# Transformer block with sparse attention and routed experts: the residual added where the shared expert's product is read, normalisations in two passes

**Profile.** One profiled execution on the slowest core, in us unless ns is written; L12 is line 12 of the kernel. 1 busy time (PEld: TensorE's weight loads), 2 busy tenths in 40 slices (PEclk: granted clock), 3 DMA queues, 4 the chain that ended last, 5 costly groups with the idle time before them and its releaser, 6 DMA issues.

```text
span 2341.9 us, 30877 instructions
## 1 busy us (share of the span) xinstructions
PE 2108.9 (90%) x9070; PEld 1451.0 (62%) x9071; DVE 1619.3 (69%) x2606; ACT 931.7 (40%) x1441; POOL 396.7 (17%) x421
## 2 busy tenths in 40 slices
PE   7978998896889999978899999999999999994997
PEld 4533444344666777744477778888888777783443
DVE  7588999796444555524667786767666777877995
ACT  2211112212233444411157675666555666661111
POOL 0000144341000000000011111111111111113662
PEclk9988999996788999988889999999999999997999
DMA  4201110004222222054269897878776998978772
GB/s 179 99 0 36 36 36 14 23 0 175 90 90 90 91 90 91 8 189 155 90 221 353 311 340 261 313 276 293 293 256 237 326 346 290 344 266 313 262 272 86
DMA packets 92382, 423.92 MB, mean 181 GB/s; under 512 B 17424, under 2 KB 18576, under 8 KB 66832
## 3 DMA queue, kind: packets, MB, share of 16 engines
q1 hardware_dynamic: 53856, 301.24, 35.3%
q0 software_dynamic: 23472, 67.14, 8.9%
q10 hardware_dynamic: 14976, 54.53, 5.7%
HBM read 374.10 MB, written 100.66 MB: 203 GB/s over the span
## 4 chain that ended last, share of the span: by engine, by line
PE 66%; DVE 20%; DMA 6%; issue 4%; ACT 3%; POOL 1%; POOLq 0%; SPq 0%; ACTq 0%; DVEq 0%
PE logit L1214 20%; PE logit L1226 10%; PE acc L985 9%; DVE at L1416 5%; PE logit L1162 5%; DVE at L1415 5%; PE turn L961 4%; PE acc L1064 4%; PE turn L1111 3%; DVE acc L1766 3%; PE logit L1041 3%; PE logit L1080 2%; DMA raw_up<-in_w_exp_up 2%; DMA y_slots<-at 2%; PE logit L1016 1%
## 5 line engine op out<-in xcount | busy, mean ns | idle before, releaser
L985 PE MATMUL acc<-at,at 128*128 128x512 f32 (+1 forms) x1024 | 411.8, 558 | 0.0
L1572 DVE TENSOR_TENSOR lo_up<-raw_up,hi_up 128x1024 fp32r<-128x1024 f32 x256 | 296.5, 1220 | 103.3 <-ACT hi_up L804 103.3
L985 PEld LDWEIGHTS acc<-at,at 128*128 128x128 f32 x1024 | 184.1, 192 | 203.3 <-issue 203.3
L804 ACT ACTIVATE hi_up<-raw_up 128x1024 fp32r<-128x1024 f32 x256 | 249.9, 1048 | 54.4 <-DMA raw_up<-in_w_exp_up 27.4
L755 ACT ACTIVATE at<-turn 128x512 f32<-128x512 f32 (+4 forms) x232 | 122.3, 534 | 282.7 <-PE turn L961 263.1
L1214 PE MATMUL logit<-hi_up,xT_hi 128*128 128x512 f32 x768 | 204.4, 409 | 25.2 <-issue 24.3
L1214 PE MATMUL logit<-hi_up,xT_lo 128*128 128x512 f32 x768 | 195.3, 396 | 0.0
L1214 PE MATMUL logit<-lo_up,xT_hi 128*128 128x512 f32 x768 | 191.0, 391 | 0.0
L961 PE MATMUL turn<-at,at 128*128 128x128 f32 x792 | 137.4, 301 | 56.5 <-DVE at L1323 17.5
L679 POOL COPY at<-idx_all 128x1 uint32 (+1 forms) x99 | 46.2, 467 | 832.4 <-PE turn L1111 721.2
L785 ACT ACTIVATE at<-acc 128x512 f32<-128x512 f32 x64 | 35.3, 551 | 355.8 <-PE acc L985 355.8
(11 more groups left out here) (223 smaller groups left out, 3414.4 us busy)
## 6 DMA issues: line engine op xcount, KB each, us to landing
raw_up<-in_w_exp_gate SPq DMA_DIRECT2D x64, 1024.0 KB, 8.8
raw_up<-in_w_exp_up SPq DMA_DIRECT2D x64, 1024.0 KB, 10.9
raw_dn<-in_w_exp_down SPq DMA_DIRECT2D x64, 1024.0 KB, 7.9
y_slots<-at ACTq DMA_DIRECT2D x104, 512.0 KB
at<-in_w_in SPq DMA_DIRECT2D x7, 2048.0 KB, 7.8
at<-in_x SPq DMA_DIRECT2D x8, 512.0 KB, 8.0
h_emb<-at SPq DMA_DIRECT2D x8, 512.0 KB, 2.6
at<-in_w_o SPq DMA_DIRECT2D x1, 4096.0 KB, 12.9
```

Source lines behind the costliest of these rows:

```text
L804: act.activation(hi[:, h], raw_w[:, h], ACT.Copy).then_inc(hi_rdy, 1)
L985: m = pe.matmul(pa[u % 2][:, 0:n], hT[:, k, t * P:(t + 1) * P], w_sl[g % 2][:, k, 0:n], start=(k == 0), stop=(k == KC - 1))
L1572: dve.tensor_tensor(lo[:, h], raw_w[:, h], hi[:, h], ALU.subtract).then_inc(done, 1)
```

**Old kernel.**

| | us |
|---|---|
| median of 3 runs | 2341.77 (2339.07 to 2343.95) |
| the profiled execution's own time | 2343.56 |
| its span in the profile | 2341.9 |
| TensorE busy | 2108.9 (90%) |
| VectorE busy | 1619.3 (69%) |
| ScalarE busy | 931.7 (40%) |
| GpSimd busy | 396.7 (17%) |
| mean granted TensorE clock | 0.94 |

**Computes.**

```python
h = layer_norm(x, ln_emb_g, ln_emb_b)
proj = h @ w_in                               # queries, keys, values of two head groups, and an indexer
out_a = dsa_mixer(...)                        # 8 heads over the 256 keys that the indexer picks per query
out_b = diff_mixer(...)                       # 4 heads of differential attention
h = layer_norm(alpha * h + concat(out_a, out_b) @ w_o, ln1_g, ln1_b)
# moe: 64 experts of width 256, 8 chosen per token, and one shared expert
routed = sum over the 8 chosen e of gate[e] * ((silu(h @ wg[e]) * (h @ wu[e])) @ wd[e])
shared = (silu(h @ w_sh_gate) * (h @ w_sh_up)) @ w_sh_down
h = layer_norm(alpha * h + routed + shared, ln2_g, ln2_b)
gate = sigmoid(h @ w_ple_gate + b_ple_gate)
out = h + gate * (p @ w_ple_proj)
```

**Change tried.** In the shared expert's phase the rows of `h_mix` are loaded into three buffers of their own (`xs`) instead of one, which must now stay until the block's product is read, and the pass that reads the product out of PSUM writes `alpha * row + product` instead of a copy. VectorE reads blocks 0 to 6 so. The last block is still copied by ScalarE. The tail loads that sum alone in place of two arrays; only for the last tile is `h_mix` loaded too and added. A gather of GpSimd no longer waits for the last turned shared rows. Every layer normalisation is computed as `(x - mean) * g`, and then, after the wait for the rsqrt, `* rstd + b`: two passes with one scalar per row and two tensors, in place of one with two scalars and two with two tensors.

```diff
@@ buffers
+        xs = [at(47184 + 1024 * i, D, name="shared_rows") for i in range(3)]
...
-        ysh = [at(o, D, name="ysh") for o in (2048, 3072, 30720)]
+        h_last = at(2048, D, name="h_last")
...
+        def rows_loaded(t):
+            return 32 * (t // 3 + 1) + (16 if t == NT - 1 else 0)
@@ sync engine
             def shared_rows(b):
-                if b:
-                    sp.wait_ge(t_rdy, turned_at["xT", b - 1])
-                sp.dma_start(xg[0], h1_d[b * P:(b + 1) * P, :]).then_inc(xs_got, 16)
+                if b >= 3:
+                    sp.wait_ge(y_out, b - 2)
+                sp.dma_start(xs[b % 3], h1_d[b * P:(b + 1) * P, :]).then_inc(xs_got[b % 3], 16)
...
-                    for dst, src in ((acc[t % 3], h1_d[ts, :]), (ysh[t % 3], y_d[ts, :]), (pt_sb[t % 3], p_t[t])):
-                        sp.dma_start(dst, src).then_inc(row_in[t % 3], 16)
+                    sp.dma_start(acc[t % 3], y_d[ts, :]).then_inc(row_in[t % 3], 16)
+                    sp.dma_start(pt_sb[t % 3], p_t[t]).then_inc(row_in[t % 3], 16)
+                    if t == NT - 1:
+                        sp.dma_start(h_last, h1_d[ts, :]).then_inc(row_in[t % 3], 16)
@@ GpSimd
             gather(1, idx_all[:, 0:1], 1)
-            pool.wait_ge(t_rdy, turned_at["xT", SHB - 1])
             gather(0, idx_all[:, 1:2], 2)
@@ TensorE
             def shared_turn(b):
-                pe.wait_ge(xs_got, 16 * (b + 1))
+                pe.wait_ge(xs_got[b % 3], 16 * (b // 3 + 1))
                 for c in range(2):
-                    turn([xg_v[0][:, 4 * c + j, :] for j in range(4)], ident)
+                    turn([xs_v[b % 3][:, 4 * c + j, :] for j in range(4)], ident)
@@ VectorE
             def norm_scale(src, dst, g, slot):
+                link(dve.scalar_tensor_tensor(dst, src, mv[:, 0:1], g, ALU.subtract, ALU.mult))
+
+            def norm_shift(dst, b, slot, done):
                 dve.wait_ge(rstd_rdy, n_var[0])
-                link(dve.tensor_scalar(dst, src, mv[:, 0:1], rs[:, slot, :], ALU.subtract, ALU.mult))
-                link(dve.tensor_tensor(dst, dst, g, ALU.mult))
+                dve.scalar_tensor_tensor(dst, dst, rs[:, slot, :], b, ALU.mult, ALU.add).then_inc(done, 1)
 
             def layer_norm(src, dst, g, b, slot, done):
                 norm_stats(src, slot)
                 norm_scale(src, dst, g, slot)
-                dve.tensor_tensor(dst, dst, b, ALU.add).then_inc(done, 1)
+                norm_shift(dst, b, slot, done)
...
-                dve.tensor_copy(y_sb, lg[1][:, :]).then_inc(y_out, 1)
+                dve.scalar_tensor_tensor(y_sb, xs[g % 3], ALPHA, lg[1][:, :], ALU.mult, ALU.add).then_inc(y_out, 1)
...
                     if t and k == MIX_AT + 1:
                         norm_scale(h1, h1, g1, 0)
-                        dve.tensor_tensor(h1, h1, b1, ALU.add).then_inc(h1_rdy, 1)
+                        norm_shift(h1, b1, 0, h1_rdy)
...
             for t in range(NT):
                 a = acc[t % 3]
-                dve.wait_ge(row_in[t % 3], 48 * (t // 3 + 1))
-                link(dve.scalar_tensor_tensor(a, a, ALPHA, ysh[t % 3], ALU.mult, ALU.add))
+                dve.wait_ge(row_in[t % 3], rows_loaded(t))
+                if t == NT - 1:
+                    link(dve.scalar_tensor_tensor(a, h_last, ALPHA, a, ALU.mult, ALU.add))
```

More of the change, by code:

```diff
@@ L184, in build @@
         xg_v = [v.rearrange("p (q k) -> p k q", k=KC) for v in xg]
+        xs_v = [v.rearrange("p (q k) -> p k q", k=KC) for v in xs]
         hid_v = hid.rearrange("p (q j) -> p j q", j=2)
@@ L307, in build @@
         sh_in = sem("shared_weights_in")
-        xs_got = sem("shared_rows_in")
+        xs_got = [sem(f"shared_rows_in{i}") for i in range(3)]
         ru_in = [sem(f"gate_up_in{i}") for i in range(3)]
@@ L1272, in _ @@
             for t in range(NT):
-                pe.wait_ge(row_in[t % 3], 48 * (t // 3 + 1))
+                pe.wait_ge(row_in[t % 3], rows_loaded(t))
                 turn2([pt_sb[t % 3][:, j * P:(j + 1) * P] for j in range(2)])
```

**Effect.** Run time went down by 0.9%.

| | before | after |
|---|---|---|
| median, us | 2342.86 (4 runs, 2339.07 to 2345.77) | 2321.70 (4 runs, 2320.18 to 2322.37) |
| ratio | | 0.991 (95% interval 0.9893 to 0.9927) |
| span of the profiled execution, us | 2341.9 | 2320.7 |
| TensorE / VectorE busy, us | 2108.9 / 1619.3 | 2106.8 / 1593.7 |

The kernel is 21.2 us faster, by the medians and by the two spans alike. These rows are of the timeline of the tail after the change (start us, busy us, engine, line, operation); they answer to the earlier trace rows.

The account below looks back on a forecast made before the run. The prediction took VectorE's chain to pace the tail until TensorE takes over, with gathers bounding its first tile. Gains of 14 (tail), 2.5 (start) and 3.5 us (attention) sum to 20 us, giving 2322 us, range 2313 to 2330.

Parts of the forecast that it names:

- The tail changes its limit: Tail: pace passes from VectorE (21.8 us per tile) to TensorE (some 19.5), about 2.3 us per tile over five tiles.
- The working behind the 14 us: Tail: VectorE alone needs about 19.1 us per tile; about 10 us from the pace, plus the first tile's gain.
- The routed experts: Routed experts' stretch: put at 975 us and untouched by the change.
- The first tile bound by gathers: Tail's first tile: three 0.5 MB loads fall out, 3.7 us, of which VectorE uses 3.3, plus 1.5 us of normalisation.
- A normalisation 1.5 us shorter: Tail: two passes of about 1.24 us, the first covering the rsqrt, replace 3.9 us, so 1.5 us go per tile.
- a danger for the rsqrt and the gathers: Tail, slower case: VectorE passes hold back GpSimd's rsqrt and gather descriptors, gathers pace; about 2347 us, slower 0.02.
- The start: Start: two embedding normalisations ahead of the first matmul get shorter, 2.5 us gained.
- Attention: Attention stage: a tensor_scalar of 0.73 us leaves the chain in most of seven tiles, 3.5 us gained.
- The shared expert's phase: Shared expert's phase: a copy out of PSUM becomes a pass of the same length, with no gain or loss put down.

**Why the prediction was right, and where its terms were not.**

The forecast was 2322 us, and 2321.7 us were measured. The main cause of the gain is the tail, where VectorE's passes set the pace and TensorE waited for them: in the traces it takes 201.3 us in place of 216.1, 14.8 of the 21.2 us. The second is the attention stage: with its normalisations alone put back to three passes the kernel took 2330.83 us, 9.1 us more. Some 3 to 6 us of what the two give are lost elsewhere.

- **The tail changes its limit (predicted a period of 19.5 us, 14 us in all): right.** VectorE's chain had a period of 21.8 us. The two-pass normalisations alone brought it to 20.8 us (tail 8.7 us shorter), the residual added early alone to 20.55 us (9.9 us shorter), and both together to 19.55 us, while TensorE's work per tile takes 19.47 us and no longer waits. With one more VectorE pass of 1.3 us per tile left out, TensorE's period stayed 19.47 us and the kernel at 2322.74 us. The two separate gains would add up to 18.6 us, but 14.8 came. Over TensorE's last six steps from tile to tile, the part above 19.47 us each was 9.4 us before; the normalisations alone took off 5.5 and the residual alone 5.1, and both together could take off no more than the 9.4, which is 1.2 us of the difference. Another 1.5 us is the last tile's 32 matmuls, which went from 15.52 to 14.00 us with either part alone, and 0.9 us is the first tile's, which differ from trace to trace (15.5 to 16.5 us).
- **The working behind the 14 us had small errors that did not matter.** VectorE's own need was put at 19.1 us per tile, and its period is 19.55 us, so the two engines are level, where VectorE was expected to have 0.4 us per tile to spare. 2.3 us over five tiles is 11.5 us and not about 10; in the trace before it is four tiles that are 21.8 us long, and the tail behind its first tile's start gained 10.5 us. Three loads of 0.52 MB at 401 GB/s are 3.9 us and not 3.7. The routed experts, put down at 975 us and as untouched, take 950 us in both traces.
- **The first tile bound by gathers (predicted 3.3 us, and 1.5 us of its normalisation): right for the first part.** Before, VectorE waited 2.2 us for gathered rows between its additions; afterwards the eight additions run as one block of 10.53 us. With the pass that fell out that is 3.4 us. From VectorE's first pass of the tile to TensorE's first transposes of it 4.3 us were gained, of 4.8 predicted.
- **A normalisation 1.5 us shorter, as its first pass covers GpSimd's rsqrt: missed, it is 1.0 us.** The rsqrt of 0.56 us takes 1.54 us beside a VectorE pass with two tensors in SBUF, and ends only after that pass. The Trainium skill, "SBUF — State Buffer", section "Who interferes with whom", says that a VectorE instruction with two SBUF inputs contends with a GpSimd instruction that reads SBUF. The trace agrees: 0.42 us lie between the end of the pass and the end of the rsqrt. The prediction named this block as a danger for the rsqrt and the gathers, but did not put it into its own term. In the tail it used up VectorE's margin and cost no time, as TensorE paced.
- **The start (predicted 2.5 us): mis-sized.** The transposes ahead of the first projection come 2.0 us earlier (17.37 against 19.40 us), 1.0 us for each of two normalisations. But the 32 matmuls behind them take 10.57 us in place of 9.37: their early part runs at half rate until about 23 us in both traces. 0.8 us are left by 58 us. The step that failed took an earlier start as a gain at full rate. By the first output product even these are gone: it came at 599.6 us in place of 597.8. The trace before may be the lucky one: the four traces with two-pass normalisations at the start have 599.4 to 600.2 us, but the one other with three passes has 601.8. This stays open.
- **Attention (predicted 3.5 us, as a pass of 0.73 us that leaves the chain in most of seven tiles): the mechanism was right and the size was off.** The pass does leave the wait of TensorE, in all seven tiles, 5.1 us together. But at two of these points, the fourth and the sixth tile, TensorE's matmuls ran at half rate for some microseconds behind the longer wait, and behind the shorter they did not, so that each gave 2.3 us. From the first output product to the seventh tile's router product it took 401 us in each of three traces with three passes, and 389 to 395 us in three with two. The Trainium skill, "TensorE: Matmul & The Clock Gate", section "What's actually happening", gives the two levels as 1.2 GHz when idle and 2.4 GHz when busy; the trace agrees, as from the start of the same eight matmuls to the next transposes it took 1.71 us behind the longer wait and 0.90 us behind the shorter, a factor of 1.9.
- **The shared expert's phase was taken as untouched: missed.** The pass that reads the product is indeed no longer than the copy (1.22 us), but from the seventh tile's router product to the first gathered rows turned it took 180.0 to 180.5 us in all four traces of kernels with the residual's part, and 177.0 and 176.2 us in the two without. In these four, three loads of rows are issued together, and the first, which TensorE waits for, lands after 14.4 to 14.6 us in place of 13.1 to 13.3. The remaining 2 to 3 us are not explained, and no run had the loads alone. The first product behind that wait also took 9.93 us in place of 8.84, but with the normalisations alone, and so a single load, it took 10.17 us, so this part is not of the loads.

So the number was met partly by luck. By the two traces the tail gave 14.8 us for 14, attention 12.0 for 3.5, the start took 1.8 where it should have given 2.5, and the shared phase took 3.5 where nothing was put down: what attention gave too much nearly made up for what the other two lacked.

**What to carry to other kernels.**

Before crediting an engine with a pass saved in a loop, find the time per turn of the next engine in the row: here TensorE's 19.47 us per tile left 9.4 us to gain over six tiles, and a further VectorE pass left out gave nothing. A wait of TensorE can cost more than its length, here 2.3 us for 0.73 in two tiles of the last four and only its length in the other two; look at the durations of the same matmuls behind it, not at the wait alone. And loads issued together for later use may delay the one that is waited for now: it landed 1.0 to 1.5 us later here, though no run had this alone.

**What was unexpected of the hardware.**

- A GpSimd operation on 128x1 elements took 0.56 us with VectorE idle and 1.54 us when a 1.28 us VectorE pass with two SBUF tensors started 0.16 us before it.
- With a wait of TensorE of 0.95 us in place of 0.23, at the same point of the attention stage, the granted clock of the 60 us around it was 0.97 and not 1.00, and matmuls just behind it took nearly twice as long (1.91 against 1.06 us).
- Kernels with the same attention code differed by 5.5 us between two executions in that stretch (389.1 and 394.6 us), while the three with the longer waits agreed within 0.4 us.
